# Expert rows fetched, added, normed, transposed and multiplied tile by tile in the stage after the experts

## The chip, the cores and the metric

The kernel runs on one core of a Trainium2 chip. The metric is the device time of one launch in microseconds, lower is better. TensorE (PE in the profile) multiplies, VectorE (DVE), ScalarE (ACT) and GpSimd (POOL) do the element-wise work, SyncE (SP) issues most loads, and GpSimd issues the gathers by index. PEld is TensorE's load of stationary operands.

## What is computed

The reference is a chain of four layers over 512 rows of 1024 features, in f32. The first two (a gated delta rule, then block-sparse attention, NSA) each end in a mixture of experts; the last two mix three branches. What the change touches are the two seams behind the mixtures:

```python
def first_block(...):
    for layer in range(2):
        ...                                                  # mixer
        h = layer_norm(ALPHA * h + mix, ln_mix_g[layer], ln_mix_b[layer])
        ffn = hier_moe(h, ...)                               # two of 16 experts per row, weighted
        h = layer_norm(ALPHA * h + ffn, ln_ffn_g[layer], ln_ffn_b[layer])
        if layer == 0:
            shared = nsa_shared_kv(h, nsa_w_kv, ...)         # layer 1's NSA: h @ w_kv, h @ w_in
def second_block(x, ...):
    for l in range(2):
        xn = rmsnorm(x, pre_g[l])
        proj = xn @ w_in[l]
        ...
```

So behind layer 0's experts stand add, layer norm, and a product with the NSA weights; behind layer 1's experts stand add, layer norm, a second norm (rms) and a product with the first branch layer's input weights.

## The kernel before, in words

The 512 rows are four tiles (TT = 4) of 128 rows, held in `g.h` as [128, 4, 1024]. A product needs its operand turned (features on partitions): TensorE transposes a tile into PSUM in two halves of four 128x128 blocks, ScalarE evicts the halves as the high part `g.xh`, VectorE subtracts for the low part `g.xl`, and each product is three matmuls (hi by hi, lo by hi, hi by lo). The weights are split in the same way: SP loads a unit of 128x2048 f32 (`wf`), ScalarE copies the high part (`hi`, line 153, `wh`), GpSimd subtracts (`lo`, line 159, `wl`). There are two units per block of 512 columns, with one buffer each: the next block's unit 0 waits for `unit0_used`, unit 1 for `acc_ready`.

The program is a row of stages. A stage is a block of five instruction streams, one per engine, each in the order in which the code is written; stages are separated by a barrier of all engines. Nothing but these orders and the semaphores decides when an instruction runs.

`stage_experts` (names `exp_`, `rt_`) works through pairs of expert blocks. After the last pair, SP stores the last result rows to `moe_rows` in HBM, VectorE copies a single element when they have landed (line 1927), GpSimd then issues eight gathers by index (line 1860; for each tile two, of 128 rows of 1024), and VectorE adds each pair into `g.h` with its weights (line 1934). Within the stage ScalarE and GpSimd also prepare unit 0 of the next block (`hi_first`, `lo_first`).

Layer 0 goes on in `stage_nsa_project` (names `nproj_`): `LayerNorm` per tile on VectorE (statistics 1216, aggregate 1221, centring 1225, finish 1237) and ScalarE (root 1229), `Turn` (transposes 1185, eviction 1191, low part 1196), and `multiply_tile` (line 223), which multiplies a turned tile by block 0 while the next is turned. Behind block 0 come a narrow product (line 254) and four more blocks (line 201). Gain and shift of the norm are rows spread over all partitions (`vec`), whose room later holds bias tiles and the gate.

Layer 1 goes on in a stage of its own, `stage_ffn_norm` (names `ffn_ln_`), with `LayerNorm`, `PreNorm` (square and root on ScalarE, lines 1256 and 1258, then one pass on VectorE, 1267) and `Turn`; then `stage_branch_project` (names `bprojb_`) multiplies block 0 (416 columns) and block 1 by `multiply`, which goes through unit 0 for all four tiles, then unit 1:

```python
def multiply(self, pe, b, xh, xl, weights_stationary, cols=512, after=None, beside=None):
    for u in range(2):
        self.unit_ready(pe, b, u)
        for s in range(4):
            ...
```

## Time and profile before

| | |
|---|---|
| median of 3 runs (lowest, highest) | 2655.56 us (2654.29, 2656.38) |
| the profiled execution's own time | 2657.57 us |
| its span in the trace | 2655.7 us |
| PE busy | 2418.2 us, 91% |
| DVE busy | 1212.0 us, 46% |
| ACT busy | 1030.3 us, 39% |
| POOL busy | 828.7 us, 31% |

Times inside the trace are counted from the span's start. A busy share is an average over all stages. A row of the timeline gives start, duration, engine, line, operation, output<-input, count, and in brackets the idle time of the engine before it with what ended it.

### The profile page before, as it was taken

The numbers are of one execution on the slowest core, as the hardware profiler recorded it, in microseconds if no ns is written. First come the engines' busy times: TensorE is split into PE (matmuls) and PEld (weight loads), VectorE is DVE, ScalarE is ACT, GpSimd is POOL, SyncE is SP. The second block draws the span as 40 slices with busy tenths as digits, with TensorE's granted clock in tenths as the row PEclk, the third lists the DMA queues.
The fourth block names the chain that finished last, engine by engine and source line by source line (L and its number), as shares of the span: only waits on it lengthen the run. The fifth ranks groups of instructions, "written<-read, shape, count | busy, mean of one in ns | idle before, by whom it ended". The sixth has DMA issues, their size and how long they took to land. (4 is left out here: it accounts for less than half of the span.)

```text
span 2655.7 us, 34098 instructions
## 1 busy us (share of the span) xinstructions
PE 2418.2 (91%) x13040; PEld 1895.4 (71%) x13040; DVE 1212.0 (46%) x2393; ACT 1030.3 (39%) x1738; POOL 828.7 (31%) x281
## 2 busy tenths in 40 slices
PE   6999999879977989997996699999999899999998
PEld 5888888667745866576774567667887757677886
DVE  3555542455435347846453544363122354362123
ACT  4444342134532147724553324543223424543222
POOL 2442442324442320022334222324442322324442
PEclk9999998879987989997998799999999999999999
DMA  5126111158864231115887321313322421314311
GB/s 134 48 57 230 40 48 64 54 189 284 280 232 136 85 127 50 36 50 189 281 284 238 104 87 48 107 57 121 119 92 74 131 63 53 100 64 159 96 64 72
DMA packets 251564, 315.20 MB, mean 119 GB/s; under 512 B 52608, under 2 KB 168656, under 8 KB 251424
## 3 DMA queue, kind: packets, MB, share of 16 engines
q1 hardware_dynamic: 249120, 304.89, 35.9%
q0 software_dynamic: 2304, 8.39, 0.8%
q8 instruction: 94, 1.54, 0.2%
q14 instruction: 46, 0.38, 0.0%
HBM read 277.46 MB, written 35.79 MB: 118 GB/s over the span
## 5 line engine op out<-in xcount | busy, mean ns | idle before, releaser
L159 POOL TENSOR_TENSOR branch_weights_wl<-branch_weights_wf,branch_weights_wh 128x2048 fp32r<-128x2048 f32 (+1 forms) x66 | 302.1, 4577 | 728.9 <-ACT branch_weights_wh L153 728.9
L153 ACT ACTIVATE branch_weights_wh<-branch_weights_wf 128x2048 fp32r<-128x2048 f32 (+1 forms) x66 | 124.7, 1889 | 209.3 <-PE merge_acc L201 93.4
L201 PE MATMUL bmid_acc<-xh,branch_weights_wh 128*128 128x512 f32 x320 | 148.9, 465 | 8.9 <-PEq L72 8.9
L201 PE MATMUL merge_acc<-xh,branch_weights_wh 128*128 128x512 f32 x384 | 151.5, 395 | 3.4 <-PEq L72 3.4
L538 POOL TENSOR_TENSOR in_weights_wl<-in_weights_wf,in_weights_wh 128x1024 fp32r<-128x1024 f32 x32 | 79.4, 2481 | 237.2 <-ACT in_weights_wh L534 219.7
L201 PE MATMUL merge_acc<-xh,branch_weights_wl 128*128 128x512 f32 x384 | 151.4, 394 | 0.0
L201 PE MATMUL merge_acc<-xl,branch_weights_wh 128*128 128x512 f32 x384 | 151.4, 394 | 0.0
L159 POOL TENSOR_TENSOR nsa_weights_wl<-nsa_weights_wf,nsa_weights_wh 128x2048 fp32r<-128x2048 f32 x13 | 60.3, 4643 | 289.2 <-ACT nsa_weights_wh L153 289.2
L201 PE MATMUL bmid_acc<-xl,branch_weights_wh 128*128 128x512 f32 x320 | 127.4, 398 | 0.0
L201 PE MATMUL bmid_acc<-xh,branch_weights_wl 128*128 128x512 f32 x320 | 127.3, 398 | 0.0
L1636 POOL TENSOR_TENSOR rt_wl<-rt_wf,rt_wh 128x2048 fp32r<-128x2048 f32 x16 | 82.6, 5160 | 127.8 <-ACT rt_wh L1632 127.8
L1789 PE MATMUL exp_ps_y<-rt_wf,exp_ht 128*128 128x512 f32 x256 | 118.8, 608 | 3.9 <-ACT exp_ht L1833 3.9
L562 PE MATMUL gmain_acc<-xh,in_weights_wh 128*128 128x512 f32 x256 | 110.5, 432 | 0.0
L3043 ACT ACTIVATE bmid_pt<-bmid_x 128x256 f32<-128x256 f32 (+3 forms) x128 | 55.8, 436 | 140.1 <-PE bmid_x L3010 140.1
L562 PE MATMUL gmain_acc<-xl,in_weights_wh 128*128 128x512 f32 x256 | 102.1, 399 | 0.0
L562 PE MATMUL gmain_acc<-xh,in_weights_wl 128*128 128x512 f32 x256 | 101.9, 398 | 0.0
L1889 DVE CAST exp_xl<-exp_ps_xl 128x1024 fp32r<-128x1024 f32 x32 | 39.2, 1224 | 123.7 <-PE exp_ps_gu L1768 101.7
L3406 DVE TENSOR_TENSOR merge_gate<-merge_gate,merge_b 128x512 f32<-128x512 f32 x32 | 22.0, 686 | 159.8 <-PE merge_b L3332 159.7
L1752 PE MATMUL exp_ps_xh<-exp_pick,xh 128*128 128x256 f32 x512 | 76.6, 294 | 16.0 <-DVE exp_pick L1879 12.8
L3380 ACT ACTIVATE merge_gate<-merge_acc,merge_gb 128x512 f32<-128x512 f32 x48 | 33.0, 688 | 149.3 <-DVE merge_merged L3408 75.3
L201 PEld LDWEIGHTS merge_acc<-xh,branch_weights_wh 128*128 128x128 f32 x384 | 71.9, 187 | 21.7 <-issue 4.2
L1789 PEld LDWEIGHTS exp_ps_y<-rt_wf,exp_ht 128*128 128x128 f32 x256 | 47.2, 194 | 52.9 <-issue 51.3
(609 smaller groups left out, 6525.3 us busy)
## 6 DMA issues: line engine op xcount, KB each, us to landing
branch_weights_wf<-w_in SPq DMA_DIRECT2D x56, 1024.0 KB, 5.1
rt_wf<-moe_w_down SPq DMA_DIRECT2D x32, 1024.0 KB, 5.6
in_weights_wf<-gdn_w_in SPq DMA_DIRECT2D x64, 256.0 KB, 3.4
rt_wf<-moe_w_gate SPq DMA_DIRECT2D x32, 512.0 KB, 7.3
rt_wf<-moe_w_up SPq DMA_DIRECT2D x32, 512.0 KB, 8.1
moe_rows<-rt_y SPq DMA_DIRECT2D x64, 256.0 KB, 2.1
moe_rows<-gdn_z SPq DMA_DIRECT2D x2, 6144.0 KB, 27.7
merge_bwf<-w_branch SPq DMA_DIRECT2D x12, 1024.0 KB, 5.0
```

Of the source, the lines that this page charges most:

```text
L153: act.activation(self.h[u][:, :, 0:self.cols(b)], self.s.f[u][:, :, 0:self.cols(b)], ACT.Copy).then_inc(self.s.hi_ready, 1)
L159: pool.tensor_tensor(self.l[u][:, :, 0:self.cols(b)], self.s.f[u][:, :, 0:self.cols(b)], self.h[u][:, :, 0:self.cols(b)].bitcast(F32), ALU ...
L201: mm = pe.matmul(self.acc[:, s, 0:cols], lhs[:, P * s:P * s + P], rhs, start=(u == 0 and k == 0 and n == 0), stop=(u == 1 and k == HALF - ...
L538: pool.tensor_tensor(self.l[n % 3][:], self.f[n % 3][:], self.h[n % 3][:].bitcast(F32), ALU.subtract).then_inc(self.lo_ready, 1)
L562: mm = pe.matmul(self.acc[:, tile % 3, :], w[n % 3][:, k, P * s:P * s + P], x[:, HALF * u + k, :], start=(u == 0 and k == 0 and m == 0), s ...
L1636: eng.tensor_tensor(self.l[b][u][:], self.f[b][u][:], self.h[b][u][:].bitcast(F32), ALU.subtract).then_inc(self.lo_ready[u], 1)
L1752: mm = pe.matmul(dst[:, kk // 2, 2 * P * (kk % 2):2 * P * (kk % 2) + 2 * P], src[:, t, P * k:P * k + P], pick[:, t, :], start=(t == 0), st ...
L1789: mm = pe.matmul(ps_y[:, c, :], ht[:, k, :], down[:, k, c, :], start=(k == 0), stop=(k == 1))
L1889: dve.tensor_copy(xl[:, HALF * v:HALF * v + HALF, :].rearrange("p k n -> p (k n)"), ps_xl[:].rearrange("p b n -> p (b n)")).then_inc(xl_ou ...
L3043: act.activation(self.pt[:, e, 0:width], self.ps_t[:, 0:width], ACT.Copy).then_inc(self.copied, 1)
L3380: act.activation(gate[:, f % 2, :], ws.acc[:, f, :], ACT.Sigmoid, bias=gb[:, n, 4 * j + f:4 * j + f + 1]).then_inc(ws.evicted, 1)
L3406: dve.tensor_tensor(gate[:, f % 2, :], gate[:, f % 2, :], ps_b[:, f, :], ALU.mult).then_inc(b_out, 1)
```

## The change

The gathers and the adds leave the expert stage, which now closes as soon as the last rows have landed. The next stage begins with the gathers (`RowsBack.gather` on GpSimd) and then goes tile by tile through add, norm, transposes and block 0's product. `hi_second` and `lo_second` bring unit 1 of the next block into the expert stage. The gathered rows lie in room that the stage fills only later.

In layer 0, `LateNorm` makes of each tile only (h − mean) · inv on VectorE; gain and shift act after the transposes, as per-partition factors of ScalarE's eviction, in four 128x128 pieces per half into a room, from which ScalarE copies the high part and VectorE subtracts the low part. `g.h` itself gets gain and shift later, in `finish`, at four places of the loop that evicts the following blocks; the gate's two small operations move from step 10 to step 20 of that loop. In layer 1, `stage_ffn_norm` is gone and `stage_branch_enter` (names `benter_`) takes the place of `stage_branch_project` for the first branch layer: layer norm as before, then `LatePreNorm` (square, root and scaling on ScalarE, gain after the transposes), and `multiply_tile` for block 0. Gain and shift by feature are loaded as [128, 8] at the beginning of the expert stage.

```diff
+class RowsBack:
+    def gather(self, pool):
+        for t in range(TT):
+            for k in range(2):
+                pool.indirect_dma_start(self.tiles[t][:, k, :], None, self.g.moe_rows[:, :],
+                                        bass.IndirectOffsetOnAxis(self.left.slot_i[:, k, t:t + 1], 0)).then_inc(self.back[t], 16)
+    def add(self, dve, t):
+        h = self.g.h[:, t, :]
+        dve.wait_ge(self.back[t], 32)
+        for k in range(2):
+            ...
+            dve.scalar_tensor_tensor(h, self.tiles[t][:, k, :], self.left.weight[:, k, t:t + 1], h,
+                                     ALU.mult, ALU.add).then_inc(self.added, 1)
+class LateNorm:
+    def normal(self, dve, t):
+        ...
+        dve.tensor_scalar(h, h, self.mv[:, t, 0:1], self.inv[:, t:t + 1], ALU.subtract, ALU.mult).then_inc(self.done, 1)
+    def hi(self, act, t):
+        for half in range(2):
+            n = 2 * t + half
+            act.wait_ge(self.turned, n + 1)
+            ...
+            for k in range(HALF):
+                col = HALF * half + k
+                ins = act.activation(self.rooms[half][:, k, :], self.bank(t, half)[:, k, :], ACT.Identity,
+                                     scale=self.left.gain[:, col:col + 1], bias=self.left.shift[:, col:col + 1])
+            ins.then_inc(self.spread, 1)
+            act.wait_ge(self.spread, n + 1)
+            act.activation(self.place(self.g.xh, t, half), self.rooms[half], ACT.Copy).then_inc(self.hi_done, 1)
 def stage_experts(...):          # end of the streams
             def _(act):
+                    if last:
+                        act.wait_ge(gu_done, i)
+                        nxt.hi_second(act)
             def _(pool):
                 nxt.lo_first(pool)
-                pool.wait_ge(added, 1)
-                ...              # the eight gathers
+                nxt.lo_second(pool)
             def _(dve):
-                ...              # the eight adds
 def stage_nsa_project(...):
             def _(act):
-                ws.hi(act, 0, 1)
                 for t in range(TT):
                     norm.root(act, t)
                     if t:
-                        turn.hi(act, t - 1)
+                        norm.hi(act, t - 1)
+                norm.hi(act, TT - 1)
             def _(dve):
+                narrow.split(dve, 16)
+                for t in range(TT):
+                    rows.add(dve, t)
+                    norm.stats(dve, t)
+                    norm.normal(dve, t)
+                    if t:
+                        norm.lo(dve, t - 1)
+                norm.lo(dve, TT - 1)
                 ...
+                    if p in FINISH:          # FINISH = (8, 9, 10, 16)
+                        norm.finish(dve, FINISH.index(p), n.vec[:, 0:D], n.vec[:, D:])
+def stage_branch_enter(g, a, layer, s, run, nxt, left, tiles):
+            def _(pe):
+                for t in range(TT):
+                    pre.turn(pe, t)
+                    if t:
+                        pe.wait_ge(pre.lo_done, 2 * t)
+                        ws.multiply_tile(pe, t - 1, g.xh, g.xl)
+                pe.wait_ge(pre.lo_done, 2 * TT)
+                ws.multiply_tile(pe, TT - 1, g.xh, g.xl)
+                ws.multiply(pe, 1, g.xh, g.xl, True, ws.cols(1))
+                latent.turn(pe)
+            def _(act):
+                for t in range(TT):
+                    norm.root(act, t)
+                    if t:
+                        pre.hi(act, t - 1)
+                    act.wait_ge(norm.done, t + 1)
+                    pre.root(act, t)
+                    pre.scale(act, t)
+                pre.hi(act, TT - 1)
+                ws.hi(act, 1, 0)
+            def _(dve):
+                for t in range(TT):
+                    rows.add(dve, t)
+                    if t:
+                        pre.invert(dve, t - 1)
+                    ...                      # statistics, centring and finish as before
+                    if t:
+                        pre.lo(dve, t - 1)
```

What stands on VectorE at the seam of layer 0, before: the adds of all tiles (from `rt_wf`), the stage's end, then the norms; the lines are those of the kernel before.

```order
L1927 COPY exp_slot<-exp_slot 128x1
L1934 SCALAR_TENSOR_TENSOR h<-rt_wf_2,rt_weight,h 128x1024 x2
L1934 SCALAR_TENSOR_TENSOR h<-rt_wf_0,rt_weight,h 128x1024 x2
L1934 SCALAR_TENSOR_TENSOR h<-rt_wf_1,rt_weight,h 128x1024 x2
L1934 SCALAR_TENSOR_TENSOR h<-rt_wf_2,rt_weight,h 128x1024 x2
L1693 UNCONDITIONAL_BRANCH
L2323 UNCONDITIONAL_BRANCH
L1216 BN_STATS nproj_stats<-h 128x6 x2
L1221 BN_AGGR nproj_mv<-nproj_stats 128x2
L1225 SCALAR_TENSOR_TENSOR h<-h,nproj_mv,nsa_weights_ln_vectors 128x1024
L1234 RECIPROCAL nproj_inv<-nproj_dev 128x1
L1237 SCALAR_TENSOR_TENSOR h<-h,nproj_inv,nsa_weights_ln_vectors 128x1024
```

The same place in the changed kernel, in its own line numbers (the gathered rows lie in `nsa_qt` and `nsa_kt`, the rooms are `nproj_s`):

```order
L2029 COPY exp_slot<-exp_slot 128x1
L1807 UNCONDITIONAL_BRANCH
L2415 UNCONDITIONAL_BRANCH
L252 CAST nproj_nwh<-nproj_nw 128x384
L254 TENSOR_TENSOR nproj_nwl<-nproj_nw,nproj_nwh 128x384
L1265 SCALAR_TENSOR_TENSOR h<-nsa_qt,nsa_weights_weight,h 128x1024 x2
L1284 BN_STATS nproj_stats<-h 128x6 x2
L1286 BN_AGGR nproj_mv<-nproj_stats 128x2
L1295 RECIPROCAL nproj_inv<-nproj_dev 128x1
L1297 TENSOR_SCALAR h<-h,nproj_mv,nproj_inv 128x1024
```

The adds now stand behind the stage's end, one tile's pair ahead of each tile's norm, and a norm has one pass over the tile where it had two.

On GpSimd at the same seam, before: unit 0's subtraction, the gathers, the stage's end, unit 1's subtraction.

```order
L159 TENSOR_TENSOR nsa_weights_wl<-nsa_weights_wf,nsa_weights_wh 128x2048
L1860 DMA rt_wf_2<-moe_rows,rt_slot_i 128x1024 x2
L1860 DMA rt_wf_0<-moe_rows,rt_slot_i 128x1024 x2
L1860 DMA rt_wf_1<-moe_rows,rt_slot_i 128x1024 x2
L1860 DMA rt_wf_2<-moe_rows,rt_slot_i 128x1024 x2
L1693 UNCONDITIONAL_BRANCH
L71 ISA x2
L2276 UNCONDITIONAL_BRANCH
L159 TENSOR_TENSOR nsa_weights_wl<-nsa_weights_wf,nsa_weights_wh 128x2048
L2045 MEMSET nsa_pct 128x2x512
```

And in the changed kernel:

```order
L159 TENSOR_TENSOR nsa_weights_wl<-nsa_weights_wf,nsa_weights_wh 128x2048 x2
L1807 UNCONDITIONAL_BRANCH
L71 ISA x2
L2369 UNCONDITIONAL_BRANCH
L1256 DMA nsa_qt<-moe_rows,nsa_weights_slot_i 128x1024 x4
L1256 DMA nsa_kt<-moe_rows,nsa_weights_slot_i 128x1024 x4
L2137 MEMSET nsa_pct 128x2x512
```

Both subtractions now come before the stage's end, and the gathers behind it.

On VectorE at the seam of layer 1, in the changed kernel (rows in `br_late`, rooms `benter_room`), from the end of the expert stage to the second tile:

```order
L2029 COPY exp_slot<-exp_slot 128x1
L1807 UNCONDITIONAL_BRANCH
L3030 UNCONDITIONAL_BRANCH
L1265 SCALAR_TENSOR_TENSOR h<-br_late,branch_weights_weight,h 128x1024 x2
L1222 BN_STATS benter_stats<-h 128x6 x2
L1227 BN_AGGR benter_mv<-benter_stats 128x2
L1231 SCALAR_TENSOR_TENSOR h<-h,benter_mv,benter_lng 128x1024
L1240 RECIPROCAL benter_ln_inv<-benter_ln_dev 128x1
L1243 SCALAR_TENSOR_TENSOR h<-h,benter_ln_inv,benter_lnb 128x1024
L1265 SCALAR_TENSOR_TENSOR h<-br_late,branch_weights_weight,h 128x1024 x2
L1364 RECIPROCAL benter_pre_inv<-benter_pre_dev 128x1
```

Before, the four pairs of adds stood in the expert stage here too, and the second norm's pass over the tile (line 1267) stood on VectorE; that pass is now ScalarE's, and VectorE keeps its reciprocal, behind the next tile's adds.

## Rows read from the trace of the kernel before

**Rows 1.** Waits of TensorE, 776 to 860 us: total, times, longest.

```profile
PE nproj_side L1185 <- DVE h L1237: 34.1, 2, 31.2
```

**Rows 2.** Waits of TensorE, 1436 to 1540 us.

```profile
PE ffn_ln_turn L1185 <- DVE ffn_ln_xn L1267: 43.8, 4, 29.7
```

**Rows 3.** Timeline of the seam in layer 0, 779 to 805 us.

```profile
779.76 0.60 ACT L1840 ACTIVATE rt_y<-exp_ps_y 128x512 f32<-128x512 f32 x1 [2.16 <-PE exp_ps_y L1789]
...
784.25 0.15 DVE L1927 COPY exp_slot<-exp_slot 128x1 f32<-128x1 f32 x1 [7.64 <-DMA moe_rows<-rt_y]
784.69 1.11 POOL L1860 DMA_INDIRECT rt_wf<-moe_rows,rt_slot_i  x1 [7.47 <-DVE exp_slot L1927]
...
791.56 2.61 DVE L1934 SCALAR_TENSOR_TENSOR h<-rt_wf,rt_weight,h 128x1024 f32<-128x1024 f32 x2 [7.16 <-DMA rt_wf<-moe_rows,rt_slot_i]
...
804.25 1.29 DVE L1216 BATCH_NORM_STATS2 nproj_stats<-h 128x6 f32<-128x512 f32 x2 [1.62 <-PEq L72]
```

**Rows 4.** Timeline of TensorE, where tile products, narrow product and later blocks stand.

```profile
827.35 1.04 PE L1185 MATMUL nproj_side<-ident,h 128*128 128x128 f32 x8
...
845.62 0.40 PE L254 MATMUL nproj_side<-xh,nproj_nwh 128*48 128x512 f32 x1
...
851.18 0.39 PE L201 MATMUL nproj_acc<-xh,nsa_weights_wh 128*128 128x512 f32 x1
...
1515.20 0.39 PE L201 MATMUL bprojb_acc<-xh,branch_weights_wh 128*128 128x512 f32 x1
```

**Rows 5.** Timeline of the seam in layer 1.

```profile
1443.43 0.34 SPq L1697 DMA_DIRECT2D rt_y<-ln_ffn_b  x1
1443.45 0.15 DVE L1927 COPY exp_slot<-exp_slot 128x1 f32<-128x1 f32 x1 [7.79 <-DMA moe_rows<-rt_y]
...
1451.62 10.18 DVE L1934 SCALAR_TENSOR_TENSOR h<-rt_wf,rt_weight,h 128x1024 f32<-128x1024 f32 x8 [8.01 <-DMA rt_wf<-moe_rows,rt_slot_i]
```

**Rows 6.** Windows: us, busy of PE, PEld, DVE, ACT, POOL, clock, DMA share, GB/s.

```profile
790.00:792.00 2.00, 0.00 (x0) 0.00 (x0) 0.44 (x1) 0.00 (x0) 1.69 (x2) 0.50 0.94 336
...
806.00:808.00 2.00, 0.00 (x0) 0.00 (x0) 1.29 (x3) 1.72 (x3) 1.77 (x1) 0.50 1.06 302
```

**Rows 7.** Timeline: high and low part of a unit of weights.

```profile
1506.42 1.92 ACT L153 ACTIVATE branch_weights_wh<-branch_weights_wf 128x2048 fp32r<-128x2048 f32 x1 [10.14 <-PE bprojb_acc L201]
...
1508.42 4.62 POOL L159 TENSOR_TENSOR branch_weights_wl<-branch_weights_wf,branch_weights_wh 128x2048 fp32r<-128x2048 f32 x1 [8.31 <-ACT branch_weights_wh L153]
```

**Rows 8.** Groups by line and shape: busy us, mean ns, idle before.

```profile
L1934 DVE SCALAR_TENSOR_TENSOR h<-rt_wf,rt_weight,h 128x1024 f32<-128x1024 f32 x16 | 20.2, 1284 | 16.2 <-DMA rt_wf<-moe_rows,rt_slot_i 15.8
...
L3080 DVE TENSOR_TENSOR br_yl<-br_zb,br_yh 128x512 fp32r<-128x512 f32 x8 | 5.5, 690 | 1.4 <-ACT br_yh L3037 1.4
...
L1922 DVE TENSOR_SCALAR h<-h 128x1024 f32<-128x1024 f32 x8 | 5.0, 688 | 0.1
...
L3037 ACT ACTIVATE br_yh<-br_zb 128x512 fp32r<-128x512 f32 x8 | 5.0, 631 | 9.3 <-DVE br_zb L3056 9.3
```

**Rows 9.** Timeline: one tile's norms in layer 1.

```profile
1462.76 1.29 DVE L1216 BATCH_NORM_STATS2 ffn_ln_stats<-h 128x6 f32<-128x512 f32 x2 [0.97 <-PEq L72]
...
1464.33 1.28 DVE L1225 SCALAR_TENSOR_TENSOR h<-h,ffn_ln_mv,rt_eq 128x1024 f32<-128x1024 f32 x1
...
1465.72 1.28 DVE L1237 SCALAR_TENSOR_TENSOR h<-h,ffn_ln_inv,rt_y 128x1024 f32<-128x1024 f32 x1
...
1467.04 1.06 ACT L1256 ACTIVATE ffn_ln_pre_sq<-h 128x1024 f32<-128x1024 f32 x1 [2.42 <-DVE h L1237]
...
1468.22 0.29 ACT L1258 ACTIVATE ffn_ln_pre_dev<-ffn_ln_pre_ms,eps 128x1 f32<-128x1 f32 x1
```

**Rows 10.** Timeline of ScalarE: two 128x128 evictions in a row.

```profile
94.12 0.37 ACT L707 ACTIVATE gmain_kbg<-gmain_chunk,gt_beta_egc 128x128 f32<-128x128 f32 x1 [4.17 <-PE gmain_chunk L637]
94.38 0.36 ACT L709 ACTIVATE h<-gmain_chunk,gt_krest 128x128 f32<-128x128 f32 x1
```

**Rows 11.** Window behind a wait of TensorE of 4.46 us.

```profile
1543.96:1547.96 4.00, 4.00 (x9) 2.68 (x10) 0.00 (x0) 1.89 (x1) 2.03 (x1) 0.57 0.77 243
```

More of the change, by code:

```diff
@@ L2277, in _ @@
             def _(pool):
-                ws.lo(pool, 0, (1,))
+                rows.gather(pool)
                 compress.clear(pool)
@@ L3544, in branch_layer @@
             s.latent, s.xt = latent_tiles(early), heads(early[:, 3 * BF * T - 3 * T:])
-            stage_branch_project(g, a, layer, s, runs["b"], runs["ca"])
+            if left:
+                late = s.pool1[:].rearrange("p (t k n) -> p t k n", t=3, k=2)
+                stage_branch_enter(g, a, layer, s, runs["b"], runs["ca"], left, [late[:, i] for i in range(3)])
+            else:
+                stage_branch_project(g, a, layer, s, runs["b"], runs["ca"])
             for name in ("qc", "kc", "vc"):
@@ L3629, in nsa_layer, with rows_left, by_feature, moe_layer @@
                                           (("kct", [P, NSA_G, N_CMP]), ("w1v", [P, 16, P]), ("w2k", [P, 2, DH]), ("w2v", [P, DH])))
[L3630 removed]
+            stage_nsa_project(g, a, run, out_run, n, left)
         stage_nsa_attend(g, a, n)
     stage_out_norm(g, a, "nwo", out_run, ALPHA, (a["ln_mix_g"], D), (a["ln_mix_b"], D), 1)
[L3635 removed]
+def rows_left(region):
+    left = Globals()
+    left.slot_i, left.weight = region.sb("slot_i", [P, 2, TT], I32), region.sb("weight", [P, 2, TT])
+    left.gain, left.shift = region.sb("norm_gain", [P, KT]), region.sb("norm_shift", [P, KT])
+    return left
+def by_feature(row):
+    return row.rearrange("(k p) -> p k", p=P)
+def moe_layer(g, a, layer, slots, nxt, left, loads):
     nc = g.nc
```

302 lines of the change are left out of this document (187 added, 115 removed).

## The prediction

> **What bounds the kernel now.** I read first who waits for whom on TensorE, in the two stretches where an expert stage hands over to the next projection. The wait of the first transposes for `h` is 34.1 us in layer 0 [rows 1] and that for `xn` 43.8 us in layer 1 [rows 2]: nearly the whole hand-over, and TensorE has nothing else queued there, so both lie on the path that sets the end. Then the timeline of layer 0 [rows 3]: ScalarE's last eviction but one starts at 779.76 after an idle time of 2.16; VectorE sees the stored rows at 784.25; GpSimd starts the first of eight gathers at 784.69; the first add starts at 791.56, and the norms only at 804.25, behind all eight adds and an idle time of 1.62, the stage's end. TensorE's product of that stage ends at 845.62, a narrow product fills the time to 851.18, and the next block starts there [rows 4]. Layer 1 repeats the pattern with one more stage [rows 5]: rows seen at 1443.45, first add 1451.62, norms 1462.76, product of block 0 from the stage after, block 1 from 1515.20 [rows 4]. The window rows say that DMA is nearly full while the gathers run: share 0.94 at 336 GB/s, and weight loads run at 302 GB/s [rows 6].
>
> **The change part by part.** All sums run up to the moments 845.62 and 1515.20, at which TensorE takes up work that the change leaves as it was.
>
> *Moved into the expert stage:* the hi part of the weights' second unit (1.9 us on ScalarE [rows 7]) falls into the 2.16 us before 779.76 [rows 3], and the lo part (4.6 us on GpSimd [rows 7]) ends near 784.2, when VectorE sees the stored rows. Cost nothing; if the cover is short by 0.3 us the stage ends that much later, and nothing else is queued behind it.
>
> *Start of the new stage.* Before, the gathers were issued in the old stage; now the stage closes first: 784.40 plus 1.62 gives 786.0, which is 1.3 us later than 784.69. From first issue to first add it was 6.87 us [rows 3]. The gathers now share DMA with weight loads: by their shapes layer 0 the next block's 2.1 MB and 0.2 MB of narrow weights, layer 1 1 MB of norm vectors and 2.1 MB of weights. No row has this mixture. Nearest is layer 1: with two vector loads of together 1 MB issued shortly before, the last at 1443.43, 8.17 us passed from the slot copy to the first add against 7.31 in layer 0 [rows 3, 5], so 0.86 us a megabyte: 2.0 and 2.7 us. The bounds are nothing (rows shared at no cost) and all of the loads first (2.3 and 3.1 MB at 302 GB/s [rows 6]: 7.6 and 10.4 us). I take the low values because that row has gathers in it.
>
> The Trainium skill, page "DMA: Bandwidth & Descriptors", section "Queues, rings and completion order", says that each DMA engine takes turns between the queues that have work, a packet at a time. By that rule tile 0's pair of gathers, 1 MB or 3.1 us at 336 GB/s, would take up to twice as long, 3.1 us more in each stage, and the sum below would be 1.5 us smaller.
>
> *Layer 0, tile by tile.* VectorE per tile: two adds 2.57 us [rows 8], statistics and aggregate 1.57 (start of statistics to start of centring [rows 9]). Then it waits for the root on ScalarE (0.29 [rows 9]) and applies one subtract-and-multiply (0.69, as the one-input scaling of the same tile [rows 8]): 1.3 with hand-overs. First add 786.0 + 6.87 + 2.0 = 794.9; statistics ready A0 = 799.0; tile 1's are ready at A1 = A0 + 1.3 + 4.14 = 804.5. From tile 1 on, VectorE also waits for ScalarE to evict the tile before: per half four 128x128 activations at a spacing of 0.25 [rows 10], then a copy of 0.63 [rows 8], 1.78 with the hand-over; ScalarE starts behind the root at A + 0.35, so the halves are done at A + 2.1 and A + 3.9, and the second subtract (0.69 [rows 8]) ends at A + 4.7. The spacing of tiles is 4.7 + 4.14 = 8.85: A2 = 813.3, A3 = 822.2. TensorE's tile of 24 matmuls takes 5.56 us (as the 24 of the narrow product, 845.62 to 851.18 [rows 4]) plus 1.04 for eight transposes [rows 4], so VectorE sets the pace. Tile 2's product starts at A3 + 4.7 = 826.9, tile 3's follows at once: its turned tile is ready at A3 + 8.3, under the product of tile 2. End 826.9 + 11.1 = 838.0 against 845.62: **7.6 us gained**. The next block's hi and lo (6.6 us) still start half a tile earlier and hide under the narrow product. The eight deferred multiply and add passes (1.28 each) stand ahead of evictions that come a whole unit of matmuls later; the loads queued on SP behind them feed the block after the next two: nothing.
>
> *Layer 1.* First add 1443.60 + 1.6 + 6.87 + 2.7 = 1454.8. Tile 0: adds 2.57, statistics 1.57, centring with reciprocal 1.39, finish 1.28 [rows 9]: 1461.6. The second norm needs square and root on ScalarE (1.6 from 1467.04 to past 1468.22 [rows 9]), which hides under tile 1's adds; inverse of tile 0 at T0 = 1464.4. From there per tile: statistics, centring, finish 4.35; beside it scaling on ScalarE (1.1, the size of the square [rows 9]), transposes, and two halves of 1.78, done at T + 5.95; the last subtract ends at T + 6.7, adds and inverse make it 9.5. T2 = T0 + 19; tile 3 has no adds behind it and waits for ScalarE's square and root: T3 = T2 + 7.75. Products of 416 columns take 4.5 us (5.56 by 416/512): tile 2's starts at T3 + 2.25 behind the last transposes, tile 3's ends at T3 + 11.4 = 1502.6. Before, block 1 followed block 0 without a gap, because unit 0 was freed half a block early. Tile by tile it is freed only in the last tile, 2.3 us before the end; then come hi 1.92 and lo 4.62 [rows 7], and no narrow product covers them: block 1 starts at 1502.6 − 2.3 + 6.65 = 1506.9. TensorE waits 4.3 us. After a wait of 4.5 us the granted clock averaged 0.57 over the next 4 us [rows 11], 3.4 us at the low level, 1.7 us lost; I charge it. Gain 1515.20 − 1506.9 − 1.7 = **6.6 us**. What follows in the stage hides under block 1 as before.
>
> *Sum.* 7.6 + 6.6 = 14.2 us from the profiled execution's own 2657.57 (span 2655.7) gives 2643.4. The median of the runs stands 2.0 lower at 2655.56, so the forecast is **2641** us. A change within 0.2% (5.3 us) can't be told from none.
>
> **The rivals.**
> *Gathers behind the loads.* If DMA serves the weight loads first, the waits grow by 5.6 and 7.7 us over those taken, the gain falls to about 1: 2654.5. For it speaks that DMA is full already; against it, that the gathers have a queue of their own and that 1 MB cost only 0.86 us.
> *Clock low through the tile phases (the slower side).* TensorE now works in pieces with waits of 1 to 2 us between. If it stayed at the low level, a tile's product takes twice as long (9 matmuls in 4 us [rows 11], some 10.7 a tile) and TensorE sets the pace: layer 0 from tile 0's start at A1 + 4.7 = 809.2, four times 10.7 and two lots of transposes at twice 1.04 end at 856, 10 us late; layer 1, from 1477, four times 8.7 and the same transposes end at 1516, and block 1 starts 5 us late with hi and lo and the clock. Slower by 15: 2671. It decides once about half of the tiles' products run low. Against it: a slow tile leaves no gap, and dense low-level work brought the clock back within 4 us [rows 11].
> The Trainium skill, page "TensorE: Matmul & The Clock Gate", section "HAM oscillation — how this bites in real kernels", tells of a loop whose waits dropped the clock on every turn; it is this rival, and no row here shows it for waits of 1 to 2 us.
> *More than forecast.* If sharing costs nothing and the clock holds over the 4.3 us, 4.7 + 1.7 come back: 2634.5.
> *Nothing moves.* If tile 0's rows land only with the last gather, near 799 instead of 794.9, tile-wise order gains nothing at the front: 4 us less in each stage, 2649; this is inside the range.
>
> **Chances and range.** Forecast and its near neighbours (2635 to 2649): 0.62. Less, towards gathers late: 0.16. More: 0.12. Slower through the clock: 0.10. The range 2632 to 2654 leaves out the slower rival and some of the far ends, under 2 in 10. Faster by over 0.2% (under 2650.3): 0.78; within: 0.13; slower: 0.09.
>
> **What would show it.** In layer 0 the first add 8.9 us after the stage's start; tiles on VectorE every 8.9 us; the product's end some 7 to 8 us nearer to the last expert's eviction. In layer 1 tiles every 9.5 us, then a wait of 4.3 us of TensorE for the lo of unit 0. I am wrong if the first add comes over 14 us after the stage's start, if the granted clock is at the low level beyond tile 1's product, or if GpSimd issues the gathers at a much wider spacing than now.

## The result

| | before | after |
|---|---|---|
| median of 20 runs | 2655.60 us | 2651.39 us |
| lowest, highest | 2652.84, 2660.31 | 2643.57, 2658.37 |
| ratio, 95% interval | | 0.9983, 0.9976 to 0.9991 |
| profiled execution, its span | 2657.57, 2655.7 | 2656.43, 2654.6 |

The change is worth 4.2 us (2.4 to 6.4 by the interval), where 14.2 were forecast. It is faster, since the interval lies clear of 1, but by 0.17%, inside the 0.2% that the forecast counted as no change. The tile-by-tile order does shorten both seams; but both gains are smaller than forecast, and two losses were not in the sum.

The changed kernel's runs spread more widely, and their time follows the mean granted clock of TensorE: 2657.5 to 2658.4 at 0.951, 2653.4 to 2657.7 at 0.953, 2647.4 to 2651.7 at 0.955, 2643.6 and 2645.5 at 0.957 and 0.958. The profiled execution (0.952) is one of the longer ones, 5 us above the median. Stretches that the change leaves alone differ too: from the first product of the stage behind layer 1's seam (`bmid_`) to the end, the profiles of all runs take 1111 to 1118 us. So the two seams are compared below, and not spans.

### The profile page after: what moved, and what is told of

It is laid out like the page before. It is cut to its first block and busy times, and to the rows that moved or that the text cites. A ratio compares the mean times of both kernels' runs of the same rounds, so it can differ in the third digit from the quotient of the medians.

```text
span 2654.6 us, 34152 instructions
## 1 busy us (share of the span) xinstructions
PE 2427.4 (91%) x13040; PEld 1903.1 (72%) x13040; DVE 1215.4 (46%) x2393; ACT 1056.9 (40%) x1806; POOL 827.2 (31%) x281
## 5 line engine op out<-in xcount | busy, mean ns | idle before, releaser
L1856 PE MATMUL exp_ps_xh<-exp_pick,xh 128*128 128x256 f32 x512 | 77.6, 296 | 16.0 <-DVE exp_pick L1982 12.9
```

The source lines that it names most:

```text
L1856: mm = pe.matmul(dst[:, kk // 2, 2 * P * (kk % 2):2 * P * (kk % 2) + 2 * P], src[:, t, P * k:P * k + P], pick[:, t, :], start=(t == 0), st ...
```

## The profile after

**The waits.** TensorE's waits in the changed kernel, 776 to 860 us (total, times, longest); they answer to [rows 1]:

```profile
PE nproj_side L1312 <- DVE h L1297: 23.9, 2, 20.4
...
PE nproj_acc L229 <- DVE xl L1332: 4.7, 3, 2.6
```

and those from 1436 to 1545 us to [rows 2]:

```profile
PE benter_turn L1383 <- ACT benter_z L1368: 35.8, 4, 26.2
...
PE bmid_acc L207 <- PEq L72: 5.0, 1, 5.0
...
PE benter_acc L207 <- POOL branch_weights_wl L159: 4.4, 1, 4.4
```

The long first waits are 10.8 and 3.5 us shorter. In their place stand waits inside the tile product (4.7), and in layer 1 the forecast wait for the low part of block 1's first unit. The wait of 5.0 is the stage's end; before it was 4.46 [rows 11].

**Layer 0.** The timeline of the changed kernel, all engines:

```profile
784.45 0.15 DVE L2029 COPY exp_slot<-exp_slot 128x1 f32<-128x1 f32 x1 [7.64 <-DMA moe_rows<-rt_y]
...
786.82 1.12 POOL L1256 DMA_INDIRECT nsa_qt<-moe_rows,nsa_weights_slot_i  x1 [2.64 <-POOLq L72]
...
796.40 2.61 DVE L1265 SCALAR_TENSOR_TENSOR h<-nsa_qt,nsa_weights_weight,h 128x1024 f32<-128x1024 f32 x2 [6.44 <-DMA nsa_qt<-moe_rows,nsa_weights_slot_i]
...
800.36 0.21 DVE L1286 BATCH_NORM_AGGREGATE nproj_mv<-nproj_stats 128x2 f32<-128x12 f32 x1
...
806.26 1.49 ACT L1323 ACTIVATE nproj_s<-nproj_side,nsa_weights_norm_shift,nsa_weights_norm_gain 128x128 f32<-128x128 f32 x4
...
808.44 0.69 DVE L1332 TENSOR_TENSOR xl<-nproj_s,xh 128x512 fp32r<-128x512 f32 x1 [1.04 <-ACT xh L1327]
...
810.50 0.69 DVE L1332 TENSOR_TENSOR xl<-nproj_s,xh 128x512 fp32r<-128x512 f32 x1 [1.36 <-ACT xh L1327]
...
815.06 0.21 DVE L1286 BATCH_NORM_AGGREGATE nproj_mv<-nproj_stats 128x2 f32<-128x12 f32 x1
...
824.32 0.21 DVE L1286 BATCH_NORM_AGGREGATE nproj_mv<-nproj_stats 128x2 f32<-128x12 f32 x1
...
829.75 0.71 PE L229 MATMUL nproj_acc<-nsa_weights_wh,xh 128*128 128x512 f32 x1 [2.58 <-DVE xl L1332]
...
842.44 0.40 PE L260 MATMUL nproj_side<-xh,nproj_nwh 128*48 128x512 f32 x1
```

VectorE's aggregates (line 1286) show the beat: 9.25 us a tile, and in each tile two idle times of 1.04 and 1.36 in which VectorE waits for ScalarE. The window behind TensorE's wait of 2.58 (columns as in [rows 6]) shows the clock at its low level, 1.2 of 2.4 GHz, for most of 4 us:

```profile
829.75:833.75 4.00, 4.00 (x11) 3.14 (x12) 1.32 (x3) 3.27 (x8) 0.00 (x0) 0.57 0.01 4
```

**Layer 1.** Timeline of the changed kernel:

```profile
1446.96 0.15 DVE L2029 COPY exp_slot<-exp_slot 128x1 f32<-128x1 f32 x1 [8.04 <-DMA moe_rows<-rt_y]
...
1449.19 0.99 POOL L1256 DMA_INDIRECT br_late<-moe_rows,branch_weights_slot_i  x1 [4.02 <-POOLq L72]
...
1458.94 2.61 DVE L1265 SCALAR_TENSOR_TENSOR h<-br_late,branch_weights_weight,h 128x1024 f32<-128x1024 f32 x2 [11.82 <-DMA br_late<-moe_rows,branch_weights_slot_i]
...
1471.00 1.14 ACT L1394 ACTIVATE benter_room<-benter_turn,branch_weights_norm_gain 128x128 f32<-128x128 f32 x4 [0.63 <-PE benter_turn L1383]
...
1510.04 0.79 PE L207 MATMUL benter_acc<-xh,branch_weights_wh 128*128 128x512 f32 x1 [4.39 <-POOL branch_weights_wl L159]
...
1542.06 0.77 PE L207 MATMUL bmid_acc<-xh,branch_weights_wh 128*128 128x512 f32 x1 [4.95 <-PEq L72]
```

Counted from the moment the stored rows are seen (VectorE's copy of `exp_slot`), with the forecast's own moments beside them; the narrow product starts where block 0 ends:

| us after the rows were seen | before | forecast | after |
|---|---|---|---|
| layer 0: first add | 7.31 | 10.65 | 11.95 |
| layer 0: narrow product starts | 61.37 | 53.75 | 57.99 |
| layer 1: first add | 8.17 | 11.35 | 11.98 |
| layer 1: block 1 starts | 71.75 | 63.45 | 63.08 |
| layer 1: next stage starts | 100.51 | 93.9 | 95.10 |

One execution is one draw, so I took the same moments from the other profiles that have the stage unedited. Layer 0's narrow product starts at 60.67 to 61.41 (mean of six 61.1) where the layer is as before, and at 57.57 to 58.50 (mean of eight 57.9) where it is changed: **3.3 us gained, not 7.6**. Layer 1's next stage starts at 100.6 against 95.4 (means of six and nine): **5.2, not 6.6**. Together that is 8.5, and the medians differ by 4.2. Two more places give something back.

**The expert loop**, inside which the diff moves no work. Groups by line and shape (busy us, mean ns, idle before), before:

```profile
L1752 PE MATMUL exp_ps_xh<-exp_pick,xh 128*128 128x256 f32 x512 | 76.6, 294 | 16.0 <-DVE exp_pick L1879 12.8 <-DVE exp_xl L1889 3.0
...
L1752 PE MATMUL exp_ps_xl<-exp_pick,xl 128*128 128x256 f32 x512 | 72.4, 285 | 1.1 <-DVE xl L1911 1.1
```

and after:

```profile
L1856 PE MATMUL exp_ps_xh<-exp_pick,xh 128*128 128x256 f32 x512 | 77.6, 296 | 16.0 <-DVE exp_pick L1982 12.9 <-DVE exp_xl L1992 3.0
...
L1856 PE MATMUL exp_ps_xl<-exp_pick,xl 128*128 128x256 f32 x512 | 74.5, 289 | 1.1 <-DVE xl L2014 1.1
```

The same matmuls take 296 and 289 ns instead of 294 and 285 (in a second profile of each kernel 295 and 287 instead of 294 and 286). A round of the loop (a pair of expert blocks) takes 13.07 us instead of 12.985, and from the first expert product to the last eviction each layer loses some 1.0 us.

**The score products behind layer 0's projection.** Four times, 32 small products (2.5 us) stand between the matmuls of blocks; the changed kernel's first such row:

```profile
912.69 2.50 PE L2231 MATMUL nproj_side<-nsa_kct,nsa_qt 64*128 64x31 f32 x32
```

Behind each of the four the granted clock falls to the low level for a while, with no gap on TensorE. Windows of the changed kernel:

```profile
914.00:918.00 4.00, 4.00 (x25) 3.38 (x24) 2.66 (x6) 0.67 (x1) 3.99 (x1) 0.65 0.29 89
...
924.00:928.00 4.00, 4.00 (x21) 3.30 (x21) 2.55 (x6) 0.37 (x1) 0.00 (x0) 0.68 1.09 356
...
952.00:956.00 4.00, 4.00 (x12) 3.20 (x12) 3.00 (x7) 0.62 (x1) 0.65 (x1) 0.59 0.57 133
...
962.00:966.00 4.00, 4.00 (x12) 3.15 (x13) 3.24 (x7) 1.32 (x2) 0.00 (x0) 0.62 0.82 306
```

In the profile of before the clock fell once. The way from the first score product to the next stage took 70.02 us with four falls and 65.35 with one: 1.55 a fall. In this pair of executions that alone takes back 4.7 of the 8.5. Another fall stands shortly before the end of the expert loop (at 765 us in both profiles); the loop takes about 1.5 us more with it. It is there in 24 of 28 profiled layers that end as in the changed kernel and in 7 of 12 that end as before, too few to say whether the change has a part in it.

## The experiments

Each ratio is to the kernel before in the same round of runs. That kernel's own median lay between 2655.6 and 2657.6 in the rounds, so medians of different rounds compare to some 2 us.

**One layer at a time.** Is the missing gain lost behind layer 0, or in equal parts behind both? First layer 0 changed and layer 1 as before:

```diff
-            moe_layer(g, a, 1, slots, runs[0]["b"], left, [(left.gain[:], by_feature(a["pre_g_2"][0]), True)])
-            branch_layer(g, a, 0, runs[0], runs[1]["b"], None, left)
+            moe_layer_old(g, a, 1, slots, runs[0]["b"], (a["pre_g_2"], 0))
+            branch_layer(g, a, 0, runs[0], runs[1]["b"], None, None)
```

> Layer 0 as changed, layer 1 as before. Theory 'clock': from the rows seen to the end of block 0 the seam takes 58.0 us as in the changed kernel's profile (61.4 before), 3.4 us gained; behind the four groups of small score products of the same stage the granted clock falls to the low level more often than before (four falls in the changed kernel's profile, one before, each costs 1.7 us), so the time comes out between 3.4 us faster and 3.4 us slower than before: 2652 to 2659 us, 2656 the middle. Rival 'deferred work': the passes put off to later blocks cost the time; then TensorE shows waits in the blocks behind the narrow product, at an unchanged clock, and the time is 2656 too.

Measured 2656.89 against 2656.35, ratio 1.0 (0.9991 to 1.0009); block 0's end at 57.79, four falls behind it. Layer 0's change alone, though it gains 3.3 in its own seam, gives nothing.

Then the other layer alone:

```diff
-            moe_layer(g, a, 0, slots, run, left, ...)
-            nsa_layer(g, a, run, out_run, vec, left)
+            moe_layer_old(g, a, 0, slots, run, None, (vec[:, 0:D], vec[:, D:]))
+            nsa_layer_old(g, a, run, out_run, vec)
```

> Layer 1 as changed, layer 0 as before. From the rows seen to the first product of the stage behind the seam took 95.1 us in the changed kernel's profile and 100.5 before: 5.4 us gained. Both theories: 2650 us, faster than the changed kernel or the same. If layer 1's part gained less than its profile shows (a rival in which the changed kernel's small gain comes from layer 0), 2654 or more.

Measured 2652.85, ratio 0.9984 (0.9975 to 0.9994); next stage at 95.95, one fall in layer 0. The seam gains what it gained in the full change; the median is some 3 us above what I expected. By these two runs, what the whole change gains comes from layer 1's part.

**The falls of the clock.** Can they be avoided by cutting a group of 32 small products in pieces of eight?

```diff
-    def scores(self, pe, grp):
+    def scores(self, pe, grp, hh):
...
-                        if p == SCORES[grp] and part == 0:
+                        if 0 <= p - SCORES[grp] < 2:
-                            cmp.scores(pe, grp)
+                            cmp.scores(pe, grp, 2 * (p - SCORES[grp]) + part)
```

> The changed kernel, each group of small score products (32 in a row, 2.5 us) cut into four of 8, put behind four half units of the block's matmuls. Theory 'clock': the falls of the granted clock between 905 and 970 us go (four in the changed kernel's profile, 1.7 us each); the runs show three to four of them on the mean, so 5 to 7 us: 2645 us, and the spread of the runs (15 us) shrinks. Rival 'deferred work' or falls that come anywhere: within 1.5 us of the changed kernel, 2650 to 2653.

> The kernel before, with the same cut of the score products. Theory 'clock': the one fall of its profile behind them goes (1.7 us): 2654 us. If this kernel gains as much as the changed one from the cut (5 us or more), the falls are no effect of the change and the small gain has another cause.

Measured 2666.36, ratio 1.0035 (1.0023 to 1.0047), and on the kernel before 2673.03, 1.0059 (1.0045 to 1.0072): wrong in sign. The falls behind the scores went, but a piece of eight takes 1.00 us from its start to the next instruction where a group of 32 takes 2.42, so 16.0 us instead of 9.7, and the scores come late for what follows: in each of the two profiles TensorE waits 1.8 to 1.9 and 3.7 us for it, and at three of these four waits the clock falls. TensorE of the cut changed kernel:

```profile
978.21 1.06 PE L2242 MATMUL nproj_side<-ident,nproj_s 128*31 128x128 f32 x4 [3.67 <-ACT nsa_pct L2288]
```

Two pieces of 16 instead:

```diff
-                        if 0 <= p - SCORES[grp] < 2:
-                            cmp.scores(pe, grp, 2 * (p - SCORES[grp]) + part)
+                        if p == SCORES[grp]:
+                            for hh in (2 * part, 2 * part + 1):
+                                cmp.scores(pe, grp, hh)
```

> The changed kernel, each group of small score products cut into two of 16 instead of four of 8, the second half a unit's half later. From the groups of 32 (2.42 us from their start to the next matmul) and of 8 (1.00) a group of 16 takes 1.47, so the cut costs 4 times 0.53, 2.1 us, and no wait. Theory 'clock': if 1.5 us of small products is too little for a fall, four falls of 1.7 us go, 2646.5 us. If they stay, 2653.5.

Measured 2654.36, ratio 0.9988 (0.9979 to 0.9997). No fall at all; the window of the whole stretch, with the clock at its full level throughout:

```profile
910.00:970.00 60.00, 59.60 (x352) 47.88 (x352) 25.21 (x51) 18.29 (x22) 18.61 (x5) 1.00 0.46 162
```

Yet the stretch takes 68.02 us, where one without a fall would take 63.8 uncut (65.35 less 1.55). Eight pieces at 1.47 cost 2.1 of the 4.2, two waits of 0.40 and 0.45 another 0.9; the rest was not followed. So the cut costs about as much as two to three falls.

Does the moment decide at which the scores come? I ran the narrow product twice (its result is the same), which puts all that follows 5.56 us later, on both kernels, and each kernel once more unedited:

```diff
-        for k in range(KT):
-            for m, (w, x) in enumerate(...):
+        for twice in range(2 if self.n == 3 * NSA_H else 1):
+            for k in range(KT):
+                for m, (w, x) in enumerate(...):
```

> The kernel before with layer 0's narrow product made twice (24 more matmuls, 5.56 us; its result stays), so that all that follows, the score products among it, comes 5.56 us later at an unchanged clock. Theory 'moment' (when the score products come decides how often the clock falls behind them): the number of falls in the profile changes from 1, and the median is not 2656.4 + 5.6 = 2662.0 but up to three falls of 1.7 us above it, or one below. Rival 'set by the change' (other work beside the products): 1 fall, 2662.0 within 1.

> The changed kernel with the same second narrow product. Theory 'moment': the mean number of falls changes too, so the median leaves 2651.4 + 5.6 = 2657.0 by one fall (1.7 us) or more, to either side. Rival 'set by the change': 3 to 4 falls, 2657.0 within 1.

> The changed kernel once more, for its profile. If the number of falls behind the score products is fixed for a program: four, from 65.4 to 70 us from the first score product to the next stage (70.0). If it is drawn in each execution: another number, and 1.6 to 1.7 us less for each fall less.

> The kernel before once more, for its profile. Fixed for a program: one fall, 65.4 us from the first score product to the next stage. Drawn: another number.

Measured 2663.01 with two falls for the kernel before (5.4 above its 2657.58 in the same round) and 2657.48 with three for the changed one (6.1 above its 2651.39, which is from another round). Unedited, the changed kernel took 2655.35 with two falls in 66.94 us and the kernel before 2655.39 with three in 68.43. Windows of the unedited changed kernel:

```profile
905.00:950.00 45.00, 45.00 (x269) 36.51 (x268) 15.47 (x32) 13.24 (x16) 18.94 (x4) 1.00 0.38 129
...
950.00:954.00 4.00, 4.00 (x27) 3.39 (x26) 2.55 (x6) 0.00 (x0) 1.74 (x1) 0.67 0.29 80
...
960.00:964.00 4.00, 4.00 (x24) 3.39 (x23) 2.56 (x6) 0.21 (x1) 0.00 (x0) 0.70 1.00 372
```

The first two groups, behind which the clock fell in the first profile, show no fall here. So the number is not fixed for a program: the changed kernel drew four falls and two, the kernel before one and three. Nothing is left that speaks for the "moment" theory, as both delayed kernels lie within this spread. Over all profiles with the scores uncut: layer 0 as before 1, 3, 2, 1, 3 (mean 2.0), changed 4, 2, 3, 4, 1, 3, 3, 2, 1, 1, 3, 3 (mean 2.5). Half a fall, 0.8 us, is what the change may cost here; with so few draws it may also be nothing.

**The gathers and the loads.** All loads of SP but the narrow product's weights wait until the rows of the last tile (in layer 1, for the norm vectors, of the first) have landed:

```diff
+                sp.wait_ge(rows.back[TT - 1], 32)
                 ws.load(sp, RAW)
...
+                sp.wait_ge(rows.back[0], 32)
                 norm.load(sp)
+                sp.wait_ge(rows.back[TT - 1], 32)
                 ws.load(sp, 1)
```

> The changed kernel, the loads of the new stages held back until the gathered rows are there (layer 0: the next block's weights and the compression's loads; layer 1: the norm vectors behind tile 0's rows, the rest behind tile 3's). Theory 'shared DMA': from the first gather to the first add 9.6 and 9.8 us in the changed kernel's profile, 6.9 in layer 0 before; it falls to about 6.9 in both layers, so each seam is 2.7 and 2.9 us shorter. In layer 1 the first add is 2.9 us earlier, the vectors may hold the first centring by up to 1 us. Time 2646 us, give or take 3 for the falls of the clock behind the score products. Rival 'the gathers are slow by themselves, because they are now issued at the head of a stage': the first adds stay within 0.5 us, and the time too (2651).

Measured 2649.59 against 2657.34, ratio 0.9969 (0.9957 to 0.998). First adds at 8.92 and 8.86 us after the rows, 3.0 and 3.1 earlier than in the changed kernel, and block 0 of layer 0 ends 2.9 earlier. In layer 1 the gain is more than eaten by the wait for the norm vectors: the next stage starts at 96.50, 1.1 later than the mean of the changed kernel. So the median is above the 2646 that I expected. VectorE:

```profile
1458.16 1.28 DVE L1231 SCALAR_TENSOR_TENSOR h<-h,benter_mv,benter_lng 128x1024 f32<-128x1024 f32 x1 [5.97 <-DMA benter_lnb<-ln_ffn_b]
```

**VectorE's order in layer 0.** The next tile's adds fill the time in which ScalarE evicts:

```diff
+                rows.add(dve, 0)
                 for t in range(TT):
-                    rows.add(dve, t)
                     norm.stats(dve, t)
                     norm.normal(dve, t)
+                    if t + 1 < TT:
+                        rows.add(dve, t + 1)
                     if t:
                         norm.lo(dve, t - 1)
```

> The changed kernel; in layer 0 VectorE adds the next tile's rows ahead of the low parts of the tile before, where it waited for ScalarE (2.4 us a tile). Theory 'VectorE's order sets the pace': the tiles' spacing falls from 9.25 to 6.9 us (adds 2.6, statistics 1.5, root and subtract 1.3, two low parts 1.4), tile 3's product and the end of block 0 come 6.4 us earlier, and TensorE's low stretch in tile 2's product (1.6 us lost) goes with its wait: 2645 us, give or take 3 for the falls behind the score products. Rival 'ScalarE sets the pace' (two halves of 2.06 and a root are 4.4 us a tile, so it should not) or TensorE (6.6 a tile): spacing stays above 8, gain under 3 us.

Measured 2646.08, ratio 0.9954 (0.9941 to 0.9968). VectorE's aggregates now come every 6.66 us, tile 2's product stands behind no wait and runs at the full level, and block 0 ends at 52.71, 5.3 earlier:

```profile
808.60 0.21 DVE L1286 BATCH_NORM_AGGREGATE nproj_mv<-nproj_stats 128x2 f32<-128x12 f32 x1
...
815.26 0.21 DVE L1286 BATCH_NORM_AGGREGATE nproj_mv<-nproj_stats 128x2 f32<-128x12 f32 x1
```

**The evictions.** This kernel leaves the layer norm's shift out of layer 0's turned tiles, so that ScalarE's activation has one operand that is a column per partition, not two:

```diff
-  ... ACT.Identity, scale=self.left.gain[:, col:col + 1], bias=self.left.shift[:, col:col + 1])
+  ... ACT.Copy, scale=self.left.gain[:, col:col + 1])
```

> The changed kernel, layer 0's eviction without the shift (a scale only, as layer 1's eviction has it): leaves the norm's shift out of the products. Theory 'the per-partition bias makes the pieces dearer': four 128x128 pieces take 1.14 us as in layer 1, not 1.49, a half 1.71, not 2.06, and the tiles' spacing on VectorE, which waits for both halves, falls from 9.25 to 8.55 us; tile 3's subtract and the end of block 0 come 2.1 to 2.4 us earlier (55.7 us after the rows are seen, 58.0 in the changed kernel). Rival 'the pieces are dear because of what they read': 1.49 stays.

Measured 2648.48 in one run. Spacing of tiles 8.51, block 0's end at 53.83, 4.2 earlier: 2.2 by ScalarE's shorter pieces (two spacings and the last tile), 1.6 because tile 2's product, behind a wait of 1.24 us, no longer runs at the low level, and 0.4 because the first add came earlier. Four pieces:

```profile
805.03 1.12 ACT L1323 ACTIVATE nproj_s<-nproj_side,nsa_weights_norm_gain 128x128 f32<-128x128 f32 x4
```

**A room of its own for block 1's first unit in layer 1** (high part on ScalarE in tile 2, low part on VectorE in tile 3, both ahead of the end of block 0):

```diff
-                ws.multiply(pe, 1, g.xh, g.xl, True, ws.cols(1))
+                wide.multiply(pe, 1, g.xh, g.xl, True, ws.cols(1))
...
-                ws.lo(pool, 1)
+                ws.lo(pool, 1, (1,))
...
+                        act.activation(wide.h[0], ws.s.f[0][:], ACT.Copy).then_inc(ws.s.hi_ready, 1)
...
+                wide.lo(dve, 1, (0,))
```

> The changed kernel; in layer 1 block 1's unit 0 gets room of its own, its high part made while ScalarE waits in tile 2, its low part by VectorE while it waits in tile 3 (3.8 us there against 2.8 for four times 0.69). Theory: the wait of 4.4 us ahead of block 1 goes, and with it the low clock behind it (3.0 us lost from 1510 to 1516 in the changed kernel's profile, about half of it given back if the clock is low after tile 3's wait anyway): 4.4 to 7.4 us, 2645.5. Rival 'given back in the same stage': block 1's second unit then waits for its low part on GpSimd (hi 1.9 and lo 4.5 behind the last tile, against 11 us of the first unit's matmuls, so it should not), gain under 2 us.

Measured 2643.44, ratio 0.9947 (0.9934 to 0.9961); the next stage starts at 87.88, 7.2 us earlier. TensorE goes from block 0 to block 1 without a gap, at the full level:

```profile
1501.13 0.35 PE L230 MATMUL benter_acc<-branch_weights_wl,xh 128*128 128x416 f32 x1
...
1501.32 0.40 PE L208 MATMUL benter_acc<-xh,br_spare 128*128 128x512 f32 x1
```

**All of it.** First loads behind the gathers (in layer 1 the vectors at once; the cut shows this against the edit above), layer 0's order and the room:

```diff
-                sp.wait_ge(rows.back[0], 32)
                 norm.load(sp)
                 sp.wait_ge(rows.back[TT - 1], 32)
                 ws.load(sp, 1)
```

> The changed kernel with three of the edits at once: loads behind the gathered rows (in layer 1 the norm vectors at once, since 6.0 us of wait for them ate the gain there), VectorE's order in layer 0, room of its own for block 1's unit 0 in layer 1. If they add: block 0 ends 49.8 us after the rows are seen (58.0 less 2.9 and 5.3); layer 1's first add comes 10 us after its rows (12.0 to 13.6 in the runs so far), and its next stage starts 85.5 us after them (95.1 less 7.2 and about 2.4): 17 to 18 us under the changed kernel's 2651.4, 2634 us, give or take 3 for the falls behind the score products. If they overlap (rival: with VectorE faster, tile 1's rows are late), 2640.

Then VectorE's order in layer 1 too:

```diff
-                    rows.add(dve, t)
-                    if t:
-                        pre.invert(dve, t - 1)
+                    if t == 0:
+                        rows.add(dve, t)
...
                     norm.finish(dve, t)
+                    if t + 1 < TT:
+                        rows.add(dve, t + 1)
+                        pre.invert(dve, t)
```

> As the combination, and VectorE's order in layer 1 too: the next tile's rows added ahead of the low parts of the tile before. VectorE waits about 1.0 us a tile there for ScalarE's second half; spacing falls from 9.3 to 8.4 us, three times: 2.8 us less than the combination, 2631. Rival 'ScalarE sets the pace in layer 1' (the second norm, two halves and the high part are 6.3 us a tile beside 2.1 of wait for the inverse): the spacing stays and so does the time.

Measured 2636.02, ratio 0.9926 (0.9912 to 0.9939), with block 0's end at 49.72 and the next stage of layer 1 at 86.36; and 2634.78, 0.9916 (0.9902 to 0.9929). The second has the lowest median of all versions, but the two intervals overlap, and I had expected 2631. Layer 1's order shortens the way from first add to next stage from 75.6 to 73.8; in this profile its first add came 2.0 later, so the seam itself ended no earlier (86.63).

**The expert loop.** The four small tiles that hand slots and factors to the next stage outlive the expert stage. By their sizes they put the tiles of its loop 64 bytes a partition on (gain and shift, 32 bytes each, are new); of the two operands of the matmuls above, `exp_pick` moves. A pad ahead of the loop's tiles moves them 960 bytes further, so that they lie 1024 bytes from where they were:

```diff
     with Stage(nc, f"rt{layer}") as region:
+        region.sb("pad", [P, 240])
```

> The changed kernel with 960 bytes a partition left empty ahead of the expert stage's tiles, so that the loop's own tiles stand at the same place within 1024 bytes as before. Theory 'addresses': a round of the expert loop takes 12.985 us again, and from the first expert product to the last eviction 197.4 us with a fall of the clock on the way, 195.7 without (198.4 and 196.9 in the changed kernels): 1.0 us a layer, 2649.3 from 2651.4. Rival 'the stage's other changes' (loads at its head, the second unit's parts at its end): 13.07 and 2651.4 stay.

The kernel before with its tiles moved by 64 bytes, and the last combination with the pad of 960:

```diff
+        region.sb("pad", [P, 16])
```

> The kernel before with 64 bytes a partition left empty at the same place, so that the loop's tiles stand where those of the changed kernel do. Theory 'addresses': a round takes 13.07 us, 1.0 us a layer more: 2658.5 from 2656.5. Rival: 12.985, 2656.5.

> The last combination (three edits and VectorE's order in layer 1) with the tiles of the expert stage shifted back. Theory 'addresses': 2.0 us less than the combination's 2634.8: 2632.8. Rival: no change, 2634.8.

Groups by line and shape of the padded changed kernel:

```profile
L1856 PE MATMUL exp_ps_xh<-exp_pick,xh 128*128 128x256 f32 x512 | 76.5, 294 | 16.0 <-DVE exp_pick L1982 12.8 <-DVE exp_xl L1992 3.0
...
L1856 PE MATMUL exp_ps_xl<-exp_pick,xl 128*128 128x256 f32 x512 | 72.5, 285 | 1.1 <-DVE xl L2014 1.1
```

and of before with its tiles moved by 64 bytes:

```profile
L1752 PE MATMUL exp_ps_xh<-exp_pick,xh 128*128 128x256 f32 x512 | 77.5, 295 | 16.0 <-DVE exp_pick L1879 12.8 <-DVE exp_xl L1889 3.0
...
L1752 PE MATMUL exp_ps_xl<-exp_pick,xl 128*128 128x256 f32 x512 | 74.4, 289 | 1.1 <-DVE xl L1911 1.1
```

The times of the matmuls go with the address both ways, and a round with them (12.98 to 13.02 us and 13.05 to 13.08). In total: 2649.79, ratio 0.9975 (0.9965 to 0.9985), and 2660.63, 1.0015 (1.0006 to 1.0024), twice the 2 us that I expected. The ratio of the padded kernel overlaps that of the unpadded one, so the 2 us are shown by the rounds, not by the totals. On the last combination the pad did not lower the median: 2636.61, 0.9928 (0.9915 to 0.9942), with rounds of 13.00. Which of the moved tiles matters was not tried.

## Why the prediction was wrong

The step that failed is the sum of layer 0's tiles, 7.6 us forecast and 3.3 measured: the evictions on ScalarE were priced too low, the shared DMA too, and the low clock of tile 2's product was put at nothing. Layer 1's term was off by 1.4, and the expert loop, charged at nothing beyond the moved weights, costs some 2.0.

| term, us gained | forecast | measured |
|---|---|---|
| layer 0's seam | 7.6 | 3.3 |
| layer 1's seam | 6.6 | 5.2 |
| expert loop, both layers | 0 | −2.0 |
| falls behind the scores (2.5 − 2.0 at 1.55) | 0 | −0.8, open |
| sum | 14.2 | 5.7 |

The medians say 4.2, and 5.7 lies inside their interval, so the terms together are enough to explain the result, but the medians are too coarse to test each. For layer 0 alone the same sum, 3.3 less 1.0 less 0.8, leaves 1.5, and its run showed 0 with an interval of 2.4 us to either side.

*Moved into the expert stage.* Right in layer 0: the hi and lo parts cost nothing; the slot copy still follows the start of the last eviction after the same 2.85 us. In layer 1 it is 3.25 for 3.00 in this pair of profiles, and from 2.85 to 4.24 in the others, whether changed or not.

*Start of the stage.* The stage started when forecast, but GpSimd's first gather stood 0.8 later. From there to the first add it took 9.58 and 9.75 us against 6.87 before: 2.7 and 2.9 for the shared DMA, where 2.0 and 2.7 were taken. Holding the loads back gave 3.0 and 3.1. Ten profiles have each stage's start as changed; their means are 9.4 and 10.5 us, so 2.5 and 3.7, together 6.2 where 4.7 were taken. The rule of the Trainium skill, page "DMA: Bandwidth & Descriptors", section "Queues, rings and completion order", by which the sum would have been 1.5 us smaller, lies nearer to this than the row I chose.

*Layer 0, tile by tile.* Of the 4.4 us by which the end came later than forecast in the profile (842.44 for 838.0), 1.5 had been lost by the first add (796.40 for 794.9; 0.2 of it because the rows were seen later). The spacing of 9.25 for 8.85 cost 0.8, twice the difference, and the way from the last statistics to tile 2's product 0.5 (5.2 for 4.7). Both come from ScalarE, and go without the shift (8.51 and 4.5): I priced four evictions at 0.25 apart, from a row with one column operand [rows 10], but the changed ones have two, and four take 1.49, not 1.12 to 1.14 as with one. The Trainium skill, page "ScalarE: Activation LUTs", section "What ACT_TABLE_LOAD costs", gives about 93 ns for each such operand of an activation; the trace agrees, (1.49 − 1.14) / 4 = 0.09. The last 1.6 are the clock: tile 2's product stood behind a wait of 2.58 us and ran at the low level until 833.25. That is no draw: in all eight profiles with this layer as changed the wait is 2.6 us and the way from there to block 0's end 12.6 to 12.9 us, against 11.1 in the two runs in which it is shorter or gone. I had named the low level beyond tile 1's product as a sign that I am wrong, and had charged nothing for it; the rival that it would hold through all tiles was too strong, since tiles 1 and 3 ran at the full level.

*Layer 1.* The beat and the wait came as forecast: tiles every 9.33 us (9.5 forecast), the wait for the low part 4.39 (4.3). That block 1 started at 63.08 (63.45) is in part luck. This profile has the earliest first add of the nine, and the way from there to block 1, 51.1 us for 52.1 in the forecast, covers it; in the mean of the nine the first add stands at 12.9 (11.35 forecast) and block 1 at 63.95. The size of the clock's loss was off: block 1's first 14 matmuls ran at 0.43 us apart instead of 0.23, 2.8 us for the 1.7 charged (about 2.2 in the mean). Another 0.5 is the stage's end, where TensorE waits 4.95 us instead of 4.46, in each of the nine. So the 1.4 are some 0.5 each for block 1's start, the clock and the stage's end.

*The rivals.* Gathers behind all loads: no, the first adds would have come 5.6 and 7.7 us later than forecast and came 1.3 and 0.6 later. More than forecast: no, sharing cost more and the clock fell behind the wait of 4.39. Nothing moves: no, the first add started at 796.40 and not with the last gather's rows, near 799. A gain within 0.2% had a chance of 0.13, and is what happened. The median lies inside the stated range (2632 to 2654), but not for the forecast's reasons: both seam terms came short, and two losses stood in no term.

## What to carry to other kernels

A tile-wise hand-over is worth what its slowest beat leaves: write down, per tile, which engine waits for which and fill those idle times with the next tile's first work (here 5.3 us for one moved call), and give the first weights behind it their own room (7.2 us). Read the unchanged loops after a change too: their tiles may have moved. When a total moves by a few us, take several executions before a reading of one is believed.

## What the runs showed of the hardware

- Matmuls (128x128 by 256 columns) whose streamed operand stood 64 bytes further on, with other tiles of the loop, took 287 to 289 instead of 285 to 286 ns, both ways; a round of the loop got 0.6% longer.
- 32 small f32 products (64x31, 2.5 us) between dense matmuls can be followed by a fall of the clock without any gap on TensorE, 1.55 us a time, in one to four of four places, drawn anew in each execution; in pieces of 16 or 8 none was seen right behind them, at 1.47 a piece of 16 and 1.00 a piece of 8 against 2.42 for all 32.
- Beside loads of weights on SP's queue the first pair of gathers by index (1 MB) took 9.2 to 9.9 us from issue to the add in layer 0 and 9.8 to 11.4 in layer 1; with the loads held back 6.6 in both.
